# Merge weights arranged by the host in reading order, and the MLP weight copies moved into later tiles

## The chip, the cores and the metric

One Trainium2 chip, all 8 cores. Each core runs the same program on its own share of the batch (one latent sequence of 4096 tokens and four prompts of 256 tokens) and exchanges nothing with the others. The metric is device time in microseconds (us) of the slowest core. Engine names are those of the profile: PE (TensorE matmul), PEld (its weight load), DVE (VectorE), ACT (ScalarE), POOL (GpSimd), SP (SyncE, which here only issues transfers; SPq in the rows).

## The reference

One transformer layer, cut to what matters here (`h` is the normed, modulated input):

```python
aq, ak, av, bq, bk, bv, ga, gb = split(h @ w_in)        # one input projection, 4352 columns
a_o = block attention over all keys (mixer A); b_o = neighbourhood attention (mixer B)
m = sigmoid(ga) * (a_o @ w_br_a) + sigmoid(gb) * (b_o @ w_br_b)
x = x + g1 * (m @ w_out)                                 # "merge"
x = x + g2 * squared_relu(norm(x) @ w_mlp_in) @ w_mlp_out  # "MLP"
```

All weights arrive as float32 and are used as bf16 by TensorE.

## The kernel before

The program has three stages, one after the other, each with its own SBUF tiles.

**Projections** (`projections`, 0 to about 500 us) computes the q, k and v of all 5120 tokens and stores them, transposed, in DRAM (`QAd`, `QBd`, `KTBd`, `LBd`, `HT1`).

**Mixers** (`mixers`, about 500 to 2700 us) is written as a list of units `flat`, in the order in which all engines walk through it. A unit is one block of 128 keys against one block of queries: PE computes scores (`front`), ACT takes the exponential into `PT`, PE multiplies with the values (`back`, two units later). Tiles are numbered `qi`: 0 to 3 are the prompts (16 units each, 256 queries), 4 to 11 are the latent tiles (180 units each, 512 queries). After the last unit of each head pair DVE runs `finalize`: four copies out of PSUM, a reciprocal and a multiplication into `AOA` or `AOB`. Before its first `finalize` DVE halves the gate rows `G1` (L1262), and so waits for their load (`G<-GM`). A tile's first write to `AOA` or `AOB` waits until the store of the tile before has landed. During the latent tiles the merge of an earlier tile is done in pieces between the units, at places set by the table `place`: pieces c = 0 to 31 are gates and branch products with the weights `wF` (block F = c // 4 of eight, L1206), pieces 32 to 39 multiply with `wOUT`. In latent tile 4, block F = 2 is used first at unit 38.

**MLP** (`mlp`, from about 2700 us) loads all of `W1` and `W2` as bf16 and runs 20 blocks of 256 tokens.

Only POOL issues transfers that change the type, on queue q0 (software_dynamic in the rows). At the start of mixers POOL issues all copies of weights to bf16: `wFd`, the merge weights in reading order, from `w_in`, `w_br_a` and `w_br_b`; `wOUTd`; the bias table `BT` into SBUF; the context values into `LB`; then `W1d` and `W2d` for the MLP. After that come its additions for the merge, `merged` (L1063) and `residual` (L1069). SP issues all plain loads and stores, on queue q1 (hardware_dynamic), in the order of its own loop: at the start of mixers `QA`, `QB`, two pairs of `KTB` and `LB`, and then the two halves of the gate `G1`. Before the first load of `wF` SP waits for the `wFd` copies; `mlp` waits for those of `W1d` and `W2d`.

Of the kernel before, what the change touches and what calls it, by code (L numbers as in the profile page):

```python
# [62 lines left out]
def build():  # L63
    nc = bass.Bass("TRN2", target_bir_lowering=False)

    def din(name, shape, dt=F32):
        return nc.dram_tensor(name, list(shape), dt, kind="ExternalInput").ap()
# [18 lines left out]
    w_in = din("w_in", [1024, 4352])  # L86
    qg = din("qg", [64])
    kg = din("kg", [64])
    btab = din("btab", [128, 8 * 23 * 64])
    w_br_a = din("w_br_a", [512, 1024])  # L90
    w_br_b = din("w_br_b", [512, 1024])
    w_out = din("w_out", [1024, 1024])
    w1 = din("w1", [1024, 4096])
    w2 = din("w2", [4096, 1024])
# [17 lines left out]
    wFd = dscr("wFd", [8, 128, 24, 128], BF16)  # L112
    wOUTd = dscr("wOUTd", [128, 8, 1024], BF16)
    W1d = dscr("W1d", [128, 8, 4096], BF16)
    W2d = dscr("W2d", [128, 32, 1024], BF16)
# [26 lines left out]
    wv = w_in.rearrange("(c p) n -> p c n", p=128)  # L142
# [620 lines left out]
    def mixers():  # L763
# [55 lines left out]
        with ExitStack() as st:  # L819
# [67 lines left out]
            def sp(e):  # L887
# [70 lines left out]
                for n in range(N):  # L958
                    qi = flat[n][0]
                    r = n - begin[qi]  # L960
                    g = qi - 4
                    if qi < 4:
                        if r == 0 and qi >= 1:
                            load_qb(qi)
                        if r == 4 and qi >= 1:
                            store_b(qi - 1)
                        if r == 8:
                            load_qa(qi + 1)
                        if r == 12:
                            store_a(qi)  # L970
                        if r == 2 and qi == 3:
                            load_merge(0)
                            e.wait_ge(s_cast["f"], 16 * 40)
                            load_wf(0)
                            load_wf(1)
                        if r == 14 and qi == 3:
                            e.wait_ge(s_cast["out"], 16)
                            e.dma_start(out=wOUT[:, :, :], in_=wOUTd[:, :, :]).then_inc(s_wo, 16)
                        continue
                    if r == 0:  # L980
                        load_qb(qi)
                    if r == 3 and g >= 1:
                        store_x1(g - 1, 3)
                    if r == 6:
                        store_b(qi - 1)
                    if r == 10:
                        for c in ((0, 1) if g == 0 else (g + 1,) if g < 7 else ()):
                            load_ring(c)
                    if r in (15, 51, 87, 123):
                        load_wf(8 * g + 2 * (r // 36) + 2)  # L990
                    if r in (35, 71, 107, 143):
                        load_wf(8 * g + 2 * (r // 36) + 3)
                    if r == 110:
                        load_x(g, 0)
                        load_x(g, 1)
                    if r == 146 and qi + 1 < nt:
                        load_qa(qi + 1)
                    if r == 148:
                        load_merge(g + 1)
                    if r == 150:  # L1000
                        store_a(qi)
                    if r == 152:
                        store_x1(g, 0)
                        load_x(g, 2)
                    if r == 161:
                        store_x1(g, 1)
                        load_x(g, 3)
                    if r == 170:
                        store_x1(g, 2)
# [20 lines left out]

            def pool(e):
                for f in range(8):
                    cols = slice(2304 + f * 128, 2432 + f * 128)
                    e.dma_start(out=wFd[f, :, 0:8, :], in_=wv[:, :, cols]).then_inc(s_cast["f"], 16)
                    cols = slice(3328 + f * 128, 3456 + f * 128)
                    e.dma_start(out=wFd[f, :, 8:16, :], in_=wv[:, :, cols]).then_inc(s_cast["f"], 16)
                    cols = slice(f * 128, (f + 1) * 128)
                    for h in range(2):
                        e.dma_start(out=wFd[f, h * 64:(h + 1) * 64, 16:20, :],
                                    in_=w_br_a.rearrange("(g j p) n -> g p j n", g=2, j=4)[h][:, :, cols]  # L1040
                                    ).then_inc(s_cast["f"], 16)
                    e.dma_start(out=wFd[f, :, 20:24, :],
                                in_=w_br_b.rearrange("(c p) n -> p c n", p=128)[:, :, cols]).then_inc(s_cast["f"], 16)
                e.dma_start(out=wOUTd[:, :, :], in_=w_out.rearrange("(c p) n -> p c n", p=128)).then_inc(s_cast["out"], 16)
                e.dma_start(out=BT[:, :, :, :],
                            in_=btab.rearrange("p (h e q) -> p h e q", h=8, e=23)).then_inc(s_bt, 16)
                bview = cbv.rearrange("(t p) (j e d) -> p t j e d", p=128, j=4, e=2)
                for t in range(4):
                    for h in range(2):
                        e.dma_start(out=LB[:, t, :, 128 * h:128 * h + 64], in_=bview[:, t, :, h, :]).then_inc(s_cv, 16)  # L1050
                w1v = w1.rearrange("(c p) n -> p c n", p=128)
                w2v = w2.rearrange("(c p) n -> p c n", p=128)
                for q in range(4):
                    e.dma_start(out=W1d[:, :, q * 1024:(q + 1) * 1024],
                                in_=w1v[:, :, q * 1024:(q + 1) * 1024]).then_inc(s_cast["w1"], 16)
                for q in range(4):
                    e.dma_start(out=W2d[:, q * 8:(q + 1) * 8, :], in_=w2v[:, q * 8:(q + 1) * 8, :]).then_inc(s_cast["w2"], 16)

                def merged(g, f):
                    e.wait_ge(R.out["dve"], R.read((g, 4 * f + 3)))  # L1060
                    if g >= 1 and f == 0:
                        e.wait_ge(R.full, R.filled((g - 1, 39)))
                    e.tensor_tensor(out=MT[:, f, :], in0=mm2[0][:, :], in1=mm2[1][:, :], op=ALU.add).then_inc(s_mt, 1)  # L1063

                def residual(g, s, hh):
                    cols = slice(hh * 512, (hh + 1) * 512)
                    e.wait_ge(R.out["dve"], R.read((g, 32 + 2 * s + hh)))
                    e.wait_ge(s_x[s % 2], 16 * ((4 * g + s) // 2 + 1))
                    e.tensor_tensor(out=xt[s % 2][:, cols], in0=tt[hh][:, :], in1=xt[s % 2][:, cols],  # L1069
                                    op=ALU.add).then_inc(s_x1, 1)  # L1070

                def piece(g, c):
                    if c < 32 and c % 4 == 3 and (g, c) != (9, 3):
                        merged(g, c // 4)
                    if c >= 32:
                        residual(g, (c - 32) // 2, c % 2)
                    if (g, c) == (8, 39):
                        merged(9, 0)
                for n in range(N):
                    for g, c in place.get(n, ()):  # L1080
                        piece(g, c)
                for g, c in tail:
                    piece(g, c)
                e.wait_ge(s_bt, 16)
# [537 lines left out]
    return out  # L1622


def _bias_table(nat_bias):
    nb = nat_bias[0]
    kc = np.arange(64)[:, None]
    qc = np.arange(64)[None, :]
    cstart = np.clip(qc - 8, 0, 48)
    inwin = (kc >= cstart) & (kc < cstart + 16)  # L1630
    dc = np.clip(kc - qc + 15, 0, 30)
    tab = np.full((2, 64, 8, 23, 64), NEG, np.float32)

    def blk(d):
        g = nb[:, d, :][:, dc]
        return np.where(inwin[None], g, np.float32(NEG)).transpose(1, 0, 2)
    for slot, d in enumerate([1, 0, 3, 2, 5, 4, 7, 6, 9, 8, 11, 10, 13, 12, 3, None, 5, 4, 7, 6, 9, 8]):
        if d is None:
            tab[1, :, :, slot, :] = blk(3)
            continue  # L1640
        tab[0, :, :, slot, :] = blk(d)
        tab[1, :, :, slot, :] = blk(d + 1)
    tab[0, :, :, 22, :] = blk(10)
    return np.ascontiguousarray(tab.reshape(128, 8 * 23 * 64))
# [5 lines left out]
def make_in_maps(x_prompt, x_sample, cache_a_k, cache_a_v, cache_b_k, cache_b_v, c, c_ctx,  # L1650
# [6 lines left out]
        "w_mod": f(w_mod)[0], "b_mod": f(b_mod)[0], "n1": f(norm1_g)[0], "n2": f(norm2_g)[0],  # L1657
        "w_in": f(w_in)[0], "qg": f(q_norm_g)[0],
        "kg": f(k_norm_g)[0], "btab": btab,
        "w_br_a": f(w_br_a)[0], "w_br_b": f(w_br_b)[0], "w_out": f(w_out)[0],  # L1660
        "w1": f(w_mlp_in)[0], "w2": f(w_mlp_out)[0], "gf": f(final_norm_g),
        "ident": np.eye(128, dtype=np.float32), "rope": rope,
    }
# [35 lines left out]
```

## Time and profile before

| | us |
|---|---|
| median of 3 runs | 3915.55 (3914.37 to 3919.11) |
| profiled execution, its own time | 3912.55 |
| profiled execution, span of the slowest core (core 4) | 3910.6 |
| spans of the 8 cores | 3889.9 to 3910.6 |
| PE busy on core 4 | 3442.8 (88%) |

The views below are all of core 4. Times count from the start of its span. In a view of transfers, each queue's row gives the packets, the MB written and the time that the packets took as a share of 16 DMA engines over the stretch; packets of two queues can overlap, so that shares may add up to over 100%.

### The profile page before, as it was taken

The numbers are of one execution on the slowest core, as the hardware profiler recorded it, in microseconds if no ns is written. First come the engines' busy times: TensorE is split into PE (matmuls) and PEld (weight loads), VectorE is DVE, ScalarE is ACT, GpSimd is POOL, SyncE is SP. The second block draws the span as 40 slices with busy tenths as digits, with TensorE's granted clock in tenths as the row PEclk, the third lists the DMA queues.
The fourth block names the chain that finished last, engine by engine and source line by source line (L and its number), as shares of the span: only waits on it lengthen the run. The fifth ranks groups of instructions, "written<-read, shape, count | busy, mean of one in ns | idle before, by whom it ended". The sixth has DMA issues, their size and how long they took to land. (4 is left out here: it accounts for less than half of the span.)

```text
span 3910.6 us, 60926 instructions; the slowest of 8 cores (3889.9 to 3910.6 us)
## 1 busy us (share of the span) xinstructions
PE 3442.8 (88%) x20756; PEld 1649.2 (42%) x21052; DVE 1293.5 (33%) x1635; ACT 2026.8 (52%) x2805; POOL 962.8 (25%) x851
## 2 busy tenths in 40 slices
PE   2999933499999999999999999996699999999999
PEld 0444410123233232323323232343467667766765
DVE  1466656214223242422324142242123222222322
ACT  1555522477877878777787877731133223322321
POOL 2588831001010010100101010023133333333332
PEclk7999955799999999999999999998899999999999
DMA  9964389982122131212213021245411101100110
GB/s 151 225 179 152 131 123 145 162 118 87 52 90 68 44 106 41 95 55 87 71 44 106 33 95 49 77 143 166 147 41 44 39 28 44 44 33 33 60 44 22
DMA packets 152022, 339.42 MB, mean 87 GB/s; under 512 B 41464, under 2 KB 84088, under 8 KB 148400
## 3 DMA queue, kind: packets, MB, share of 16 engines
q1 hardware_dynamic: 92992, 288.71, 22.7%
q0 software_dynamic: 58736, 46.80, 10.3%
q8 instruction: 183, 3.00, 0.3%
q14 instruction: 111, 0.91, 0.1%
HBM read 290.99 MB, written 116.44 MB: 104 GB/s over the span
## 5 line engine op out<-in xcount | busy, mean ns | idle before, releaser
L1252 ACT ACTIVATE PT<-P 128x1024 bf16<-128x1024 f32 (+2 forms) x1504 | 1405.3, 1009 | 614.4 <-PE P L1104 577.8
L1159 PE MATMUL P<-PT,VA 128*128 128x512 bf16 x2240 | 680.8, 383 | 11.0 <-issue 10.1
L1483 PE MATMUL P<-h2d,W 128*128 128x256 bf16 x5120 | 565.7, 273 | 43.7 <-ACT rl L1540 36.5
L1496 PE MATMUL P<-W,UT 128*128 128x512 bf16 x2500 | 552.5, 379 | 3.2
L1540 ACT ACTIVATE rl<-P 128x512 f32<-128x512 f32 x320 | 189.2, 592 | 695.7 <-PE P L1483 636.0
L1483 PEld LDWEIGHTS P<-h2d,W 128*128 128x128 bf16 x5120 | 502.3, 98 | 108.0 <-issue 44.4
L1104 PE MATMUL P<-QA,KTA 64*128 64x512 bf16 x2304 | 451.2, 384 | 63.8 <-ACT PT L1252 62.1
L1063 POOL TENSOR_TENSOR MT<-mmA,mmB 128x512 bf16<-128x512 f32 x80 | 101.3, 1267 | 1533.3 <-DVE mmB L1294 1533.3
L1496 PEld LDWEIGHTS P<-W,UT 128*128 128x128 bf16 x2560 | 249.7, 98 | 293.3
L1104 PEld LDWEIGHTS P<-QA,KTA 64*128 64x128 bf16 x2304 | 124.4, 93 | 560.2 <-issue 558.9
L1206 PE MATMUL P<-hTm,wF 128*128 128x512 bf16 x1055 | 258.5, 384 | 32.3 <-DMA wF<-wFd 26.1
L1450 POOL TENSOR_TENSOR UT<-rl 128x512 bf16<-128x512 f32 x160 | 194.0, 1212 | 375.1 <-ACT rl L1540 375.1
L1294 DVE SCALAR_TENSOR_TENSOR mmB<-sg,P 128x512 f32<-128x512 f32 x80 | 55.0, 687 | 672.3 <-PE P L1206 672.3
L1278 DVE RECIPROCAL rs<-rs 128x512 f32<-128x512 f32 (+1 forms) x96 | 270.7, 2820 | 10.2 <-DVE oT L1276 0.5
L1581 DVE TENSOR_TENSOR UT<-rl 128x512 bf16<-128x512 f32 x160 | 144.1, 901 | 361.6 <-ACT rl L1540 296.6
L1159 PEld LDWEIGHTS P<-PT,VA 128*128 128x128 bf16 x2304 | 147.4, 97 | 270.1 <-issue 224.6
L1594 DVE TENSOR_TENSOR x<-P,G 128x512 f32<-128x512 f32 x80 | 55.3, 691 | 501.1 <-PE P L1496 501.1
L1458 POOL TENSOR_TENSOR x<-x,x1d 128x512 f32<-128x512 f32 x80 | 101.1, 1264 | 420.4 <-DVE x L1594 420.4
L1294 DVE SCALAR_TENSOR_TENSOR mmA<-sg,P 128x512 f32<-128x512 f32 x80 | 54.9, 687 | 422.1 <-PE P L1206 378.6
L1069 POOL TENSOR_TENSOR xm<-tt,xm 128x512 f32<-128x512 f32 x80 | 99.8, 1267 | 355.3 <-DVE tt L1302 342.1
L1159 PE MATMUL P<-PT,LB 128*128 128x512 bf16 (+1 forms) x320 | 96.3, 387 | 79.7 <-DVE oT L1276 79.7
L1206 PEld LDWEIGHTS P<-hTm,wF 128*128 128x128 bf16 x1088 | 96.6, 98 | 159.0 <-issue 62.7
(163 smaller groups left out, 3388.0 us busy)
## 6 DMA issues: line engine op xcount, KB each, us to landing
wF<-wFd SPq DMA_DIRECT2D x72, 768.0 KB, 4.3
X<-xm SPq DMA_DIRECT2D x40, 512.0 KB, 2.8
x1d<-X SPq DMA_DIRECT2D x20, 1024.0 KB, 4.9
p_xt<-xs SPq DMA_DIRECT2D x32, 512.0 KB, 4.0
xm<-xs SPq DMA_DIRECT2D x32, 512.0 KB, 4.3
ys<-x SPq DMA_DIRECT2D x32, 512.0 KB, 2.6
p_wm<-w_mod POOLq DMA_DIRECT2D x12, 1024.0 KB, 24.6
HT<-p_hT SPq DMA_DIRECT2D x10, 1024.0 KB, 6.0
```

The source lines that it names most:

```text
L1063: e.tensor_tensor(out=MT[:, f, :], in0=mm2[0][:, :], in1=mm2[1][:, :], op=ALU.add).then_inc(s_mt, 1)
L1104: mm = e.matmul(ps[s + h][:, 0:T], lhsT=K, rhs=Q[r, j, 0:T], start=True, stop=True, skip_group_check=True)
L1159: mm = e.matmul(bo[:, 0:T], lhsT=V, rhs=P[:, h, 0:T], start=first, stop=last, skip_group_check=True)
L1206: mm = e.matmul(b[:, :], lhsT=wF[k][:, w0 + i, :], rhs=x[:, i, :], start=i == 0, stop=i == n - 1, skip_group_check=True)
L1252: e.activation(out=PT[n % NPT][:, :, 0:w], in_=P8[:, s:s + 2, 0:w], func=AF.Exp).then_inc(s_exp, 1)
L1278: e.reciprocal(out=rs[:, 0:T], in_=rs[:, 0:T]).then_inc(s_rc, 1)
L1294: e.scalar_tensor_tensor(out=mm2[k][:, :], in0=sg[G % 2][:, :], scalar=1.0, in1=b[:, :], op0=ALU.add, op1=ALU.mult).then_inc(R.out["dve"], 1)
L1450: e.tensor_tensor(out=UT[:, fp * 2:fp * 2 + 2, :], in0=rv, in1=rv, op=ALU.mult).then_inc(s_ut["pool"], 1)
L1483: mm = e.matmul(ps[b][:, e2 * 256:(e2 + 1) * 256], lhsT=W1[:, c, f * 128:(f + 1) * 128], rhs=h2T[k][:, c, :], start=c == 0, stop=c == 7, s ...
L1496: mm = e.matmul(ps[b][:, :], lhsT=UT[:, f, s * 128:(s + 1) * 128], rhs=W2[:, f, hh * 512:(hh + 1) * 512], start=f == 0, stop=f == 31, skip ...
L1540: e.activation(out=rl[fp % 2][:, :], in_=ps[R.bank(("u", i, fp))][:, :], func=AF.Relu).then_inc(R.out["act"], 1)
L1581: e.tensor_tensor(out=UT[:, fp * 2:fp * 2 + 2, :], in0=rv, in1=rv, op=ALU.mult).then_inc(s_ut["dve"], 1)
```

## The change

The host now builds one array `w_fuse` of eight blocks, with the columns of `w_in`, `w_br_a` and `w_br_b` in the order in which the merge reads them. POOL's 40 copies into `wFd` become eight, each of one whole block. The eight copies of the MLP weights leave the start of mixers; one each is issued in latent tiles `qi` = 5 to 8 at units 40 and 100, in the order W1, W2, W1, W2. Each keeps its size of 2 MB as written.

```diff
-    w_br_a = din("w_br_a", [512, 1024])
-    w_br_b = din("w_br_b", [512, 1024])
+    w_fuse = din("w_fuse", [8, 128, 24, 128])
...
-                            e.wait_ge(s_cast["f"], 16 * 40)
+                            e.wait_ge(s_cast["f"], 16 * 8)
...
                 for f in range(8):
-                    cols = slice(2304 + f * 128, 2432 + f * 128)
-                    e.dma_start(out=wFd[f, :, 0:8, :], in_=wv[:, :, cols]).then_inc(s_cast["f"], 16)
...
-                    e.dma_start(out=wFd[f, :, 20:24, :],
-                                in_=w_br_b.rearrange("(c p) n -> p c n", p=128)[:, :, cols]).then_inc(s_cast["f"], 16)
+                    e.dma_start(out=wFd[f, :, :, :], in_=w_fuse[f, :, :, :]).then_inc(s_cast["f"], 16)
...
-                for q in range(4):
-                    e.dma_start(out=W1d[:, :, q * 1024:(q + 1) * 1024],
-                                in_=w1v[:, :, q * 1024:(q + 1) * 1024]).then_inc(s_cast["w1"], 16)
-                for q in range(4):
-                    e.dma_start(out=W2d[:, q * 8:(q + 1) * 8, :], in_=w2v[:, q * 8:(q + 1) * 8, :]).then_inc(s_cast["w2"], 16)
+                def cast_mlp(q):
+                    h = q // 2
+                    if q % 2 == 0:
+                        e.dma_start(out=W1d[:, :, h * 1024:(h + 1) * 1024],
+                                    in_=w1.rearrange("(c p) n -> p c n", p=128)[:, :, h * 1024:(h + 1) * 1024]
+                                    ).then_inc(s_cast["w1"], 16)
+                    else:
+                        e.dma_start(out=W2d[:, h * 8:(h + 1) * 8, :],
+                                    in_=w2.rearrange("(c p) n -> p c n", p=128)[:, h * 8:(h + 1) * 8, :]
+                                    ).then_inc(s_cast["w2"], 16)
...
                 for n in range(N):
                     for g, c in place.get(n, ()):
                         piece(g, c)
+                    qi = flat[n][0]
+                    if qi >= 5 and n - begin[qi] in (40, 100) and 2 * (qi - 5) + (n - begin[qi]) // 100 < 8:
+                        cast_mlp(2 * (qi - 5) + (n - begin[qi]) // 100)
...
+def _fused_weights(w_in, w_br_a, w_br_b):
+    ga = w_in[:, 2304:3328].reshape(8, 128, 8, 128)
+    gb = w_in[:, 3328:4352].reshape(8, 128, 8, 128)
+    ba = w_br_a.reshape(2, 4, 64, 8, 128).transpose(1, 0, 2, 3, 4).reshape(4, 128, 8, 128)
+    bb = w_br_b.reshape(4, 128, 8, 128)
+    return np.ascontiguousarray(np.concatenate([ga, gb, ba, bb], axis=0).transpose(2, 1, 0, 3))
```

On POOL at the start of mixers, before the change, one block of `wFd` takes the five copies of the first four rows; they stand eight times, and the last rows are what follows them:

```order
L1034 DMA wFd<-w_in 128x8x128
L1036 DMA wFd<-w_in 128x8x128
L1039 DMA wFd<-w_br_a 64x4x128 x2
L1042 DMA wFd<-w_br_b 128x4x128
...
L1044 DMA wOUTd<-w_out 1024x1x1024
L1045 DMA BT<-btab 128x11776
L1050 DMA LB<-cbv 128x4x64 x8
L1054 DMA W1d<-w 1024x1x1024 x4
L1057 DMA W2d<-w 128x8x1024 x4
L1063 TENSOR_TENSOR MT<-mmA,mmB 128x512 x8
```

At the same place in the changed kernel, and on to the first two copies for the MLP:

```order
L1032 DMA wFd<-w_fuse 32x12288 x8
L1033 DMA wOUTd<-w_out 1024x1x1024
L1034 DMA BT<-btab 128x11776
L1039 DMA LB<-cbv 128x4x64 x8
L1056 TENSOR_TENSOR MT<-mmA,mmB 128x512 x8
L1062 TENSOR_TENSOR xm<-tt,xm 128x512 x8
L1056 TENSOR_TENSOR MT<-mmA,mmB 128x512 x2
L1044 DMA W1d<-w 1024x1x1024
L1056 TENSOR_TENSOR MT<-mmA,mmB 128x512 x3
L1048 DMA W2d<-w 128x8x1024
```

A block is now both read and written as one piece of memory, and the transfer is built as 32 runs of 12288 elements where it was 3072 runs of 128; the MLP copies stand behind additions of the merge of a later tile.

On SP nothing moves; the loads at the start of mixers stand as they did (changed kernel):

```order
L891 DMA QA<-QAd 128x4x256
L897 DMA QB<-QBd 128x4x256
L951 DMA KTB<-KTBd 128x4x512
L952 DMA LB<-LBd 128x3072
L951 DMA KTB<-KTBd 128x4x512
L952 DMA LB<-LBd 128x3072
L955 DMA G_0<-GM 128x1024
L955 DMA G_1<-GM 128x1024
```

The two halves of the gate are still the last of eight loads.

## Rows read from the trace of the kernel before

**Rows 1.** The page: busy tenths and granted clock in 40 slices of 97.8 us

```profile
PE   2999933499999999999999999996699999999999
PEclk7999955799999999999999999998899999999999
DMA  9964389982122131212213021245411101100110
```

**Rows 2.** Stretches: span, busy us (x) per engine, PE clock, DMA share, GB/s

```profile
620.00:640.00 20.00, 3.57 (x16) 0.96 (x16) 6.46 (x10) 2.44 (x5) 0.00 (x0) 0.50 1.05 162
760.00:780.00 20.00, 0.00 (x0) 0.00 (x0) 4.22 (x3) 0.00 (x0) 0.00 (x0) 0.55 0.99 170
800.00:820.00 20.00, 19.16 (x87) 5.95 (x90) 1.37 (x2) 17.42 (x20) 1.27 (x1) 1.00 1.04 133
```

**Rows 3.** Waits of DVE, 500 to 900: us in total, times, longest

```profile
DVE AOB L1283 <- DMA AOBd<-AOB: 42.7, 2, 27.1
DVE G L1262 <- DMA G<-GM: 30.3, 1, 30.3
```

**Rows 4.** Waits of PE, 500 to 860

```profile
PE P L1206 <- DMA wF<-wFd: 26.1, 1, 26.1
```

**Rows 5.** Timeline of DVE: start us, us, instruction [idle before]

```profile
535.51 1.29 DVE L1262 TENSOR_SCALAR G<-G 128x1024 f32<-128x1024 f32 x2 [30.32 <-DMA G<-GM]
536.98 0.43 DVE L1273 COPY rs<-P 64x256 f32<-64x256 f32 x1 [0.17 <-DVE G L1262]
...
541.20 0.43 DVE L1273 COPY rs<-P 64x256 f32<-64x256 f32 x1
...
716.23 0.43 DVE L1283 TENSOR_TENSOR AOB<-oT,rs 128x256 bf16<-128x256 f32 x1
```

**Rows 6.** Timeline of SP: first and last load at the start of mixers

```profile
504.00 0.62 SPq L892 DMA_DIRECT2D QA<-QAd  x1
...
508.87 2.24 SPq L956 DMA_DIRECT2D G<-GM  x2
```

**Rows 7.** Timeline of SP: loads of QB, at the start of latent tiles 4, 5, 6

```profile
706.97 0.32 SPq L898 DMA_DIRECT2D QB<-QBd  x1
...
968.45 0.32 SPq L898 DMA_DIRECT2D QB<-QBd  x1
...
1198.20 0.32 SPq L898 DMA_DIRECT2D QB<-QBd  x1
```

**Rows 8.** Timeline of POOL: wait for room, then the last casts

```profile
571.77 0.88 POOL L1034 DMA_DIRECT2D wFd<-w_in  x1 [48.94 <-issue]
```

**Rows 9.** Transfers, 504 to 520: packets, MB, share of 16 engines

```profile
q1 hardware_dynamic: 2190, 2.44, 57.1%
q0 software_dynamic: 1893, 0.48, 34.6%
```

**Rows 10.** Transfers, 520 to 535

```profile
q1 hardware_dynamic: 498, 1.75, 64.5%
q0 software_dynamic: 2355, 0.58, 42.4%
```

**Rows 11.** Transfers, 625 to 630 (q0 copies the table BT)

```profile
DMA packets 71, 0.78 MB, mean 156 GB/s; under 512 B 1, under 2 KB 36, under 8 KB 39
q0 software_dynamic: 36, 0.76, 101.2%
q1 hardware_dynamic: 35, 0.02, 1.7%
```

**Rows 12.** Transfers, 720 to 760 (q0 copies W1 and W2)

```profile
q0 software_dynamic: 1470, 2.96, 65.5%
q1 hardware_dynamic: 1463, 3.39, 35.5%
```

**Rows 13.** Transfers, 790 to 800 (q0 alone, copies W2)

```profile
DMA packets 533, 1.09 MB, mean 109 GB/s; under 512 B 3, under 2 KB 3, under 8 KB 533
q0 software_dynamic: 533, 1.09, 104.4%
```

**Rows 14.** Transfers, 540 to 550 (q0 copies wFd)

```profile
q0 software_dynamic: 3751, 0.93, 113.1%
```

More of the change, by code:

```diff
@@ L1032, in pool @@
                 for f in range(8):
-                    cols = slice(2304 + f * 128, 2432 + f * 128)
-                    e.dma_start(out=wFd[f, :, 0:8, :], in_=wv[:, :, cols]).then_inc(s_cast["f"], 16)
[L1035 to L1041, printed above, removed]
-                    e.dma_start(out=wFd[f, :, 20:24, :],
-                                in_=w_br_b.rearrange("(c p) n -> p c n", p=128)[:, :, cols]).then_inc(s_cast["f"], 16)
+                    e.dma_start(out=wFd[f, :, :, :], in_=w_fuse[f, :, :, :]).then_inc(s_cast["f"], 16)
                 e.dma_start(out=wOUTd[:, :, :], in_=w_out.rearrange("(c p) n -> p c n", p=128)).then_inc(s_cast["out"], 16)
@@ L1050, in pool @@
                         e.dma_start(out=LB[:, t, :, 128 * h:128 * h + 64], in_=bview[:, t, :, h, :]).then_inc(s_cv, 16)
-                w1v = w1.rearrange("(c p) n -> p c n", p=128)
-                w2v = w2.rearrange("(c p) n -> p c n", p=128)
-                for q in range(4):
-                    e.dma_start(out=W1d[:, :, q * 1024:(q + 1) * 1024],
-                                in_=w1v[:, :, q * 1024:(q + 1) * 1024]).then_inc(s_cast["w1"], 16)
-                for q in range(4):
-                    e.dma_start(out=W2d[:, q * 8:(q + 1) * 8, :], in_=w2v[:, q * 8:(q + 1) * 8, :]).then_inc(s_cast["w2"], 16)
+                def cast_mlp(q):
[8 more added lines that the diff above has]
+                                    ).then_inc(s_cast["w2"], 16)
                 def merged(g, f):
@@ L1659, in make_in_maps @@
         "kg": f(k_norm_g)[0], "btab": btab,
-        "w_br_a": f(w_br_a)[0], "w_br_b": f(w_br_b)[0], "w_out": f(w_out)[0],
+        "w_fuse": _fused_weights(f(w_in)[0], f(w_br_a)[0], f(w_br_b)[0]), "w_out": f(w_out)[0],
         "w1": f(w_mlp_in)[0], "w2": f(w_mlp_out)[0], "gf": f(final_norm_g),
```

## The prediction

> **What bounds the kernel now.** I read the page's slices first [rows 1]. PE is at nine tenths or more nearly everywhere, so only slices where it isn't can give anything. The start and the passage to the MLP, near 2700 us, are not touched. What is left are slices 6 to 8, about 490 to 780 us, with PE at 3 to 4 tenths, its clock at 5 to 7 tenths and DMA at 8 to 9. The stretches [rows 2] show why a faster PE wouldn't help there: the DMA engines are at 0.99 to 1.05 of their time while PE, DVE and ACT stand still or nearly so. The waits say on which transfers: DVE 30.3 us for the gate `G<-GM` and 42.7 us for stores of `AOB` [rows 3], PE 26.1 us for a block of `wF` [rows 4]. The timeline of DVE [rows 5] gives the pace of the rest: from one `finalize` to the next 541.20 - 536.98 = 4.22 us, with PE waiting for it. The 32 of the prompts need 32 x 4.22 = 135.0 us; they took from 536.98 to 716.66, that is 179.7. So the prompts lose **44.7 us** to transfers. The starts of the latent tiles [rows 7] give the last part: tile 4 took 261.5 us, tile 5 took 229.75, so tile 4 loses 31.7. Of these some 3 are the slow prompt end that still runs past 706.97; **28.7 us** come from the late `wF` and the halved clock behind it.
>
> **What the change removes.** In these 200 us queue q0 holds 28.7 MB of copies, by their shapes as written; 16.8 of them are for the MLP, which starts 2000 us later. They go. What is left there is wFd 6.29 MB, wOUTd 2.10, BT 3.01 and LB 0.5, which at the rates below are gone after some 110 us. The late `AOB` store fell in the copy of BT and behind it in those of W1 [rows 2, 11], and the late `wF` in W1 and W2 [rows 12]. After the change both fall behind the last copy, in empty queues. I take back all 44.7 and 28.7, together 73.4 us. POOL's wait for room, 48.9 us [rows 8], goes too and is worth nothing: no engine waited for POOL there.
>
> **What it adds.** The same 6.29 MB now lie in long pieces, and all of the eight blocks, wOUTd and BT are issued within some 10 us, as nothing fills POOL's queue. The question is what that does to the loads ahead of the gate. The rows of transfers answer it. While q0 copied BT in pieces of 21 KB, q1 got 35 packets through for 36 of q0 and moved 0.02 MB in 5 us [rows 11]; with W1 in pieces of 2 KB it was 1463 for 1470 [rows 12]. The two queues take turns, one packet each, whatever the size. Before, the turns of q0 at the gate were cheap: 256 bytes each. Check: QA is issued at 504.0 [rows 6]; until 535 q1 took 0.571 x 16 + 0.645 x 15 = 18.8 us of every engine's time and q0 0.346 x 16 + 0.424 x 15 = 11.9 [rows 9, 10]; 504.0 + 18.8 + 11.9 = 534.7, and the gate's halving starts at 535.5. So the sum of both is the time of the gate, with 0.8 us over.
>
> After, q1 has the same (2190 + 498) / 16 = 168 packets per engine, of which QA's 32 are nearly out when q0 starts. q0's are few and long. Per engine: 8 x 32 / 16 = 16 of wFd, 1024 / 16 = 64 of wOUTd (rows of 2 KB), 128 / 16 = 8 of BT. That is 88, fewer than the 135 still ahead of the gate's last: **everything up to BT is served before the gate.** Its time:
> - wFd: a copy from DRAM to DRAM ran at 109 GB/s in pieces of 2 KB [rows 13] and at 93 in 256 bytes [rows 14]. BT, written to SBUF in long pieces, ran at 152 [rows 11]. Long pieces to DRAM are shown nowhere. Bounds: 6.29 / 109 = 57.7 us and 6.29 / 156 = 40.3 (at all that moved in [rows 11]). Size did little between the two DRAM rows, eightfold for a sixth, so I stay near them: 115 GB/s, 55 us.
> - wOUTd: 2.10 / 109 = 19.3 us. BT: 3.01 / 156 = 19.3 us.
> - LB: 135 - 88 = 47 small turns at 10 x 16 / 3767, 0.042 us each with that stretch's few others [rows 14], 2 us.
>
> Gate: 504.0 + 0.8 + 18.8 + 55 + 19.3 + 19.3 + 2 = 619.2, against 535.5: **83.7 us later.** DVE can't finalize without it, PE stops after the third score as it does now, and ACT behind it.
>
> The Trainium skill's page "DMA: Bandwidth & Descriptors", in its section "Anatomy of one DMA", fits a copy at 2.0 us plus its bytes over 436 GB/s; by its written bytes a block would take 3.8 us and eight 30, and the sum would end 25 us lower than mine. The W2 copies here ran at a quarter of that rate, 109 GB/s [rows 13], so the trace doesn't bear it out for casts from DRAM to DRAM, and the sum stays with the rows.
>
> **MLP copies in tiles 5 to 8.** Each is 2.10 MB, 19.3 us at 109 GB/s. I cost them at nothing: at 800 to 820 the same copies ran beside PE at 19.16 of 20 us [rows 2]. Turns of 2 KB cost a `wF` load of 8 packets per engine 8 x 0.3 = 2.4 us, and `wF` has some 19 units of about 1.3 us to land. POOL's next addition comes several units later. If that cover failed once, the price is another wait like the 26.1.
>
> **Sum.** +83.7 - 44.7 - 28.7 = +10.3. The profiled execution took 3912.55, so 3922.9; the median of the runs stands 3.0 above it, so about **3925 us**. With all bounds: wFd 40 to 58, and q1's 18.8 down to 13 if its loads overlap the long copies (shares over 100% show some overlap), so -10 to +13, from 3905 to 3929.
>
> **Rivals.**
> - **Both queues share by bytes, not by turns (faster).** Then the gate waits for some 4.2 MB of q0, as much as q1 moves (2.44 + 1.75): 504.8 + 18.8 + 4.2 / 115 = 560, 24.6 later, sum -49: **3867**. Against it: 0.76 MB to 0.02 in [rows 11]. For it: only one kind of long copy is in the trace, and that one went to SBUF.
> - **q1's small pieces go out in bundles (faster).** If a turn of q1 took a dozen pieces, its 135 would be about 11 turns, all beside the 16 of wFd: 504.8 + 18.8 + 11 / 16 x 55 = 561, 25.8 later, sum -47.6: **3868**. Against it: 35 to 36 and 1463 to 1470, pieces against pieces, one to one [rows 11, 12]. The Trainium skill has such a rule, in the page "DMA: Bandwidth & Descriptors", section "Queues, rings and completion order": an engine changes queues only between packets, and a packet typically holds 9 to 17 descriptors. This trace agrees with the first half; its counts don't show the second.
> - **The long copies don't hold the gate at all (faster).** If q0 started behind the loads, the gate would land at 535 or before, and all 73.4 are gained: **3842**. Against it: q0 had 1893 packets through by 520 [rows 9].
> - **The cover in tiles 5 to 8 is thin (slower).** Two late `wF` or merge additions at 13 to 26 us on top of my sum: **3955**. For it: 26.1 happened once [rows 4]; against it, then q1 was backed up by other loads.
> - **No change**, as gain and loss are near each other: the sum passes zero where wFd takes 45 us, that is 140 GB/s, and at the 156 of BT [rows 11] it would be -4.4, or 3911. Both are inside my bounds.
>
> **How the numbers follow.** A measurement of this kernel tells about 0.2%, 7.8 us, from nothing. My mechanism (gate behind wFd, wOUTd and BT) 0.67: its range of 3905 to 3929, with 5 us on each side for other cores, splits into slower 0.38, same 0.27, faster 0.02. Sharing by bytes 0.09 and bundles 0.08, no hold 0.05: faster. Thin cover 0.05, slower. The rest, 0.06, is the same. Faster 0.24, same 0.33, slower 0.43. The range takes in the rivals of bytes and bundles and leaves out the no-hold case and most of the thin cover: 3865 to 3942.
>
> **What would show it.** Right: DVE's wait for `G<-GM` of 100 to 120 us instead of 30.3; BT landed before the gate; in 510 to 550 nearly as many packets of q1 as of q0, of 24 KB there; then 32 finalizes at 4.22 without a wait for `AOBd<-AOB`, 135 us in all; tile 4 at about 233 us; no `wF` wait; tiles 5 to 8 at 229.7. Wrong: a gate before 590 means turns or rates are other than I read; tiles 5 to 8 above 231 mean that the moved copies are not hidden.

## The result, and the profile after

The changed kernel is slower. Its median is 3930.3 us against 3915.6 (14 runs each); the ratio is 1.0035, with a 95% interval of 1.0025 to 1.0045, or about 14 us. Comparisons leave out executions in which one half of the chip ran at a lower clock, so a median over all runs can lie well above the runs that a ratio uses. The profiled execution took 3937.66 us, the slowest of those in the ratio, with a span of 3935.8 on core 4; it overstates the loss.

The page of the changed kernel, its slices of 98.4 us, beside [rows 1]:

```profile
PE   2999912599999999999999999996599999999999
PEclk7999955699999999999999999998799999999999
DMA  9965384412343334334213021245411101110110
```

The hole at slices 6 to 8 has another shape: PE at 1, 2, 5 instead of 3, 3, 4, then 9 at once. The waits of DVE from 490 to 900 us (total, times, longest), which answer to [rows 3], say what it is made of:

```profile
DVE G L1258 <- DMA G<-GM: 116.7, 1, 116.7
```

The gate's wait went from 30.3 to 116.7 us, and the waits for stores of `AOB`, 42.7 us before, are gone, as is PE's 26.1 for `wF` of [rows 4]. DVE's timeline, beside [rows 5]: the gate, the first copy, and the last multiplication of the prompts.

```profile
625.48 1.29 DVE L1258 TENSOR_SCALAR G<-G 128x1024 f32<-128x1024 f32 x2 [116.73 <-DMA G<-GM]
626.95 0.43 DVE L1269 COPY rs<-P 64x256 f32<-64x256 f32 x1 [0.17 <-DVE G L1258]
...
762.06 0.42 DVE L1279 TENSOR_TENSOR AOB<-oT,rs 128x256 bf16<-128x256 f32 x1
```

From 626.95 to 762.48 are 135.5 us for 32 finalizes: they now run without a break. SP's timeline, beside [rows 6, 7], with the first load, two loads that block SP itself, the gate, and the starts of tiles 4, 5 and 6:

```profile
507.56 0.62 SPq L891 DMA_DIRECT2D QA<-QAd  x1
508.23 0.62 SPq L897 DMA_DIRECT2D QB<-QBd  x1
...
511.41 18.70 SPq L951 DMA_DIRECT2D KTB<-KTBd  x1
530.45 41.60 SPq L952 DMA_DIRECT2D LB<-LBd  x1
572.11 5.80 SPq L955 DMA_DIRECT2D G<-GM  x2
...
752.80 0.32 SPq L897 DMA_DIRECT2D QB<-QBd  x1
...
986.15 0.32 SPq L897 DMA_DIRECT2D QB<-QBd  x1
...
1215.90 0.32 SPq L897 DMA_DIRECT2D QB<-QBd  x1
```

Two intervals sum it up, and the experiments are read by them. **Start to tile 4** (first `QB` load to that of tile 4) was 706.97 - 504.67 = 202.3 us and is 752.80 - 508.23 = 244.6. **Tile 4** was 261.5 and is 233.35; tile 5 is 229.75 as before. The balance on core 4 is +42.3 - 28.1 = +14.2. The medians of the eight cores, 202.3 to 243.3 and 259.4 to 233.4, give +15.0. The measured loss is 14. What the profiled pair differs by beyond that lies outside these two intervals: 3.6 us ahead of mixers, and some 6 in the load of the MLP weights, whose first stretch varies from 121 to 133 us among seven profiles of kernels that have it in common; I take both for scatter.

Last, q0 against q1. In the changed kernel from 520 to 525, when q0 copies `wFd`, and from 600 to 605, when it copies BT (packets, MB, share of 16 engines):

```profile
q0 software_dynamic: 22, 0.52, 91.2%
q1 hardware_dynamic: 21, 0.01, 1.0%
```

```profile
q0 software_dynamic: 38, 0.89, 99.4%
q1 hardware_dynamic: 37, 0.04, 3.0%
```

One packet each, as in [rows 11, 12]; q1 moves 0.01 MB in the first of these stretches. The count needs both queues to have work on an engine. From 510 to 550, the stretch named in the prediction, it is 744 of q1 to 256 of q0, because QA's 512 packets went out by 512, when q0 was only starting; from 520 to 550 it is 197 to 198. [Rows 10] look like an exception, with 2355 packets of q0 to 498 of q1. Cut at 530, where q1 begins to run dry on some engines while others still serve the gate, they agree as well; the kernel before, 520 to 530 and 530 to 535:

```profile
q1 hardware_dynamic: 430, 1.54, 80.4%
q0 software_dynamic: 435, 0.11, 14.7%
```

```profile
q0 software_dynamic: 1920, 0.48, 97.7%
q1 hardware_dynamic: 68, 0.22, 32.6%
```

And in the changed kernel over the whole wait, 507 to 625:

```profile
q0 software_dynamic: 3283, 11.62, 81.7%
q1 hardware_dynamic: 2686, 4.19, 17.5%
```

The shares of 118 us are 96.4 and 20.7. Before the gate q0 has moved all of wFd, wOUTd and BT; BT landed at 615.0.

### The profile page after: what moved, and what is told of

The parts are those of the page before. It is cut to its first block and busy times, and to the rows that moved or that the text cites. A ratio compares the mean times of both kernels' runs of the same rounds, so it can differ in the third digit from the quotient of the medians.

```text
span 3935.8 us, 60894 instructions; the slowest of 8 cores (3907.4 to 3935.8 us)
## 1 busy us (share of the span) xinstructions
PE 3444.2 (88%) x20756; PEld 1650.1 (42%) x21052; DVE 1293.9 (33%) x1635; ACT 2026.6 (51%) x2805; POOL 938.0 (24%) x819
## 5 line engine op out<-in xcount | busy, mean ns | idle before, releaser
L1155 PE MATMUL P<-PT,VA 128*128 128x512 bf16 x2240 | 680.4, 383 | 11.1 <-issue 10.1
L1479 PE MATMUL P<-h2d,W 128*128 128x256 bf16 x5120 | 568.0, 274 | 47.1 <-ACT rl L1536 36.4
L1155 PE MATMUL P<-PT,VAp 128*128 128x256 bf16 x64 | 19.1, 401 | 145.6 <-DVE oT L1272 145.6
```

The lines of the kernel that those rows point to most:

```text
L1155: mm = e.matmul(bo[:, 0:T], lhsT=V, rhs=P[:, h, 0:T], start=first, stop=last, skip_group_check=True)
L1479: mm = e.matmul(ps[b][:, e2 * 256:(e2 + 1) * 256], lhsT=W1[:, c, f * 128:(f + 1) * 128], rhs=h2T[k][:, c, :], start=c == 0, stop=c == 7, s ...
```

## The experiments

The theory: **turns**. The two queues take turns packet by packet, so a load in q1 with many small pieces waits for as many packets of q0, however long they are. The rival: **amount**. The gate waits for all that POOL could hand over at once, whatever its packets, since short copies held POOL up (48.9 us, [rows 8]) and long ones don't.

**1. The two parts apart.** The short copies with the MLP copies spread:

```diff
@@ kernel before @@
-                for q in range(4):
-                    e.dma_start(out=W1d[...
+ cast_mlp(...) in tiles 5 to 8, as in the change
```

> The kernel before with only the second part of the change: the 40 short copies into wFd stay, the eight MLP copies move into tiles 5 to 8. Theory of turns (q0 and q1 take turns packet by packet, so the size of q0's packets sets how long q1 waits): the gate lands as before, DVE's wait for it 28 to 33 us; the copies up to LB are those of before, so the 15.6 us wait for the AOB store in the BT copy stays, and the second of 27.1 and the wF wait of 26.1 with its slow clock go: 57 us less than before, near 3858. Rival theory of amount (the gate waits for all that POOL could hand over, whatever its packets): the same here, as POOL is still held up in the wFd copies. If the moved copies cost something in tiles 5 to 8, those tiles are longer than 229.7 us and the sum is above 3865.

Two runs, 3856 and 3858, against 3904. Start to tile 4 fell to 174.8 us on the slowest core, tile 4 to 233.7. More runs of the same kernel give an interval:

> The first experiment again (short copies into wFd, MLP copies spread), with more rounds, to get an interval for its ratio. From two undisturbed runs near 3857 against 3904: a ratio of 0.987 to 0.989.

Ratio **0.9864 (0.9840 to 0.9888)**, some 53 us faster; the first expectation was 57, and the second, 0.987 to 0.989, lies a little above the ratio but mostly inside its interval. DVE's wait for the gate, and PE's for QB, in the later profile:

```profile
DVE G L1268 <- DMA G<-GM: 27.7, 1, 27.7
```

```profile
PE P L1110 <- DMA QB<-QBd: 22.2, 1, 22.2
```

The gate comes as before, and one wait is left in the copy of BT. On four cores, this one among them, it falls on QB and is 19 to 23 us where 15.6 were expected for AOB; on the other four it is AOB's, at 10 to 12. The 6.6 us more on this core would cover the miss of 4.

The long copies with the MLP copies at the start:

```diff
@@ changed kernel @@
-                def cast_mlp(q): ...
+ the eight copies of W1 and W2 behind LB, as before
```

> The changed kernel with only the first part: eight long copies into wFd, the MLP copies back at the start of mixers behind LB. Turns: DVE's wait for the gate 115 to 120 us as in the changed kernel (+84 to +86 against before); then W1 and W2 are copied from about 630 to 790 us in packets of 2 KB: the AOB wait in BT goes (-17), the one of 27 stays about as it is, the wF wait goes because all copies end before unit 38 of tile 4 (-28.7): +39 against before, near 3955. Amount: nearly the same for the gate. If long copies alone were harmless, this would be at or below before.

Ratio 1.0211 (1.0135 to 1.0287), but from two runs that are far apart (3969.8 and 4003.7). In the higher one, which is the profiled one, cores 4 to 7 took 3990 to 4002 us and cores 0 to 3 took 3942 to 3963, so I read the lower: 65 us slower. The intervals, which lie early in the program and hardly differ between the two groups of cores, say +60 (below). The gate's wait was 109 to 117 us by core, at or a little under the 115 to 120 expected. The expectation of 3955 was too low: PE also waited for the small loads of the prompts, which I had costed at nothing beside packets of 2 KB. On core 1:

```profile
PE P L1094 <- DMA QA<-QAd: 28.3, 5, 13.4
PE P L1094 <- DMA QB<-QBd: 21.5, 3, 7.8
```

The longest wait for QA, 13.4, is for the very first load of the stage; PE has such a wait of 8 to 14 us in every run here but the one with the gate first, before and changed alike (8.6 and 10.6 on core 4), and it belongs to no copy. The other seven come to 36.4 us on core 1, where the kernel before had 29.0, and to 38.5 on core 4, where it had 8.2.

Medians of the eight cores, in us:

| | start to tile 4 | tile 4 |
|---|---|---|
| before | 202.3 | 259.4 |
| long copies alone | 288.3 | 233.4 |
| MLP copies spread alone | 170.4 | 233.1 |
| both (the change) | 243.3 | 233.4 |

So the first part alone loses 60 to 65, the second alone gains 53, and the change is what is left of a loss and a gain that are both several times its own size. They don't simply add up: the 26 us of tile 4 come back with either part alone and can be had only once, and in the stretch to tile 4 the two would add to +54.1 where both together give +41.0.

**2. The size of a packet.** Same bytes, same eight copies, all handed over at once; only a gap behind each row keeps the pieces apart.

```diff
@@ changed kernel @@
-    wFd = dscr("wFd", [8, 128, 24, 128], BF16)
+    wFd = dscr("wFd", [8, 128, 3, 1152], BF16)
-  e.dma_start(out=wFd[f, :, :, :], in_=w_fuse[f, :, :, :])
+  e.dma_start(out=wFd[f, :, :, 0:1024], in_=w_fuse[f, :, :, :])
```

> The changed kernel, but wFd is laid out with gaps (rows of 1152, of which 1024 are used), so that each of the eight copies is 384 runs of 2 KB instead of 32 of 24 KB; same bytes, same eight instructions, all handed over at once. The loads of wF read 2 KB runs too. Turns: per engine 192 turns of 2 KB for wFd, of which q1's 135 pieces meet 135 at 0.295 us each: gate at 504.8 + 18.8 + 40 = 564 on the clock of before, that is a wait of DVE of about 58 us instead of 116.7, and 55 us less than the changed kernel; BT is copied during the prompts, with up to 10 us of waits: near 3875. Amount: the gate wait stays at 110 us or more and the time at 3925 or more.

```profile
DVE G L1260 <- DMA G<-GM: 71.1, 1, 71.1
```

The cores show 63.8 to 71.1. Amount expected 110 or more, and falls. Turns expected 58: on core 5 q0 got 2796 packets through until 577, 175 per engine where I had counted 135:

```profile
q0 software_dynamic: 2796, 5.51, 66.9%
q1 hardware_dynamic: 2688, 4.19, 28.5%
```

The turns themselves hold: from 520 to 550 it is 1294 to 1297. Of the rest, 480 of q0's packets fall in the last 12 us, beside 70 of q1, when most engines had nothing left of q1 and the gate waited for the last ones. With the 48.8 us that q0 had (66.9% of 73), the sum gives 504.8 + 18.8 + 48.8 = 572.4, within 5 us of the 577.0 measured; that is a check of where the time went, and no forecast. The ratio is 0.9967 (0.9955 to 0.9979), 13 us faster than before, where 40 were expected. Beside the gate, PE waits for QA:

```profile
PE P L1102 <- DMA QA<-QAd: 27.6, 2, 16.5
```

The 16.5 lie in the copy of BT; the other 11.1 are the first load's. With runs of 6 KB (a single run, 3916.6 us, so no ratio):

```diff
@@ changed kernel @@
+    wFd = dscr("wFd", [8, 128, 3200], BF16)
```

> The changed kernel with a gap behind each row of wFd (3200 elements, 3072 used): each copy is 128 runs of 6 KB instead of 32 of 24 KB. Turns: per engine 64 of wFd, 64 of wOUTd and 8 of BT are 136, as many as q1 has ahead of the gate, so the gate still waits for nearly all of it: 105 to 118 us, against 71 measured with runs of 2 KB and 116.7 with 24 KB. If the wait grew evenly with the size of a run, it would be near 79.

```profile
DVE G L1260 <- DMA G<-GM: 101.5, 1, 101.5
```

By core 94.9 to 103.6, a little under the 105 to 118 of turns and far from an even growth (79). With the kernels before and changed this makes four sizes: 256 bytes 30.3 us, 2 KB 71.1, 6 KB 101.5, 24 KB 116.7. It climbs while q1's pieces run out before q0's do, and flattens once nearly everything of q0 goes first.

**3. What of q0 is ahead of the gate.** POOL waits for the gate after `wFd`:

```diff
@@ changed kernel @@
+                e.wait_ge(s_g1, 32)
                 e.dma_start(out=wOUTd[:, :, :], in_=w_out...
```

> The changed kernel, but POOL waits for the gate's landing between the eight long wFd copies and the copies of wOUT, BT and LB. Turns with the sum of the prediction: only wFd is then served ahead of the gate, so DVE's wait falls by what wOUT and BT took, from 116.7 to about 78 us. If q1 were held for another reason than the packets of q0 that are ahead, such as a cost of the long packets that lasts, the wait would stay above 100. The time: 38 us less for the gate, up to 20 us given back where BT is copied beside the prompts, so 3895 to 3912.

```profile
DVE G L1259 <- DMA G<-GM: 71.6, 1, 71.6
```

That is core 6; by core it is 66.3 to 73.4, on core 4 43 us less than its 116.7. The prediction's terms for wOUTd, BT and LB's small turns are 40.6, and the expectation said about 78. The rest, some 70, would be wFd and q1's own time. The whole kernel came out like before, 1.0005 (0.9971 to 1.0039), inside what was expected; a load of QA takes back 16.0 us in the copies that now run later.

**4. Is it the gate, or all that stands in the queue?** Gate loads first:

```diff
@@ changed kernel @@
+                for v in range(2): ... G1[v] ...
                 load_qa(0)
                 load_qb(0)
-                for v in range(2): ... G1[v] ...
```

> The changed kernel, with the two gate loads moved from last to first of SP's eight. If the gate as such is what counts, DVE's wait falls from 116.7 us to a few and most of the 84 us comes back. Turns: everything that is in q1 when the long packets start is held, so DVE gets its gate at once, PE runs the four head pairs of mixer A at most, and then waits some 90 us or more for QA, QB or the values in LB, which land near 620: at best 17 us less than the changed kernel.

This kernel has no ratio, since none of its three executions counts for one. I read core 4 of its profile, where tile 4 took 234.0 us as elsewhere. DVE had its gate after 7.7 us, and PE waited for others:

```profile
PE P L1100 <- DMA QA<-QAd: 72.0, 1, 72.0
PE P L1100 <- DMA LB<-LBd: 34.3, 1, 34.3
```

72.0 + 34.3 = 106.3 instead of 116.7. From the first QB load (502.10) to that of tile 4 (729.22) it took 227.1 us, 17.5 less than the changed kernel, as turns had it (at best 17). The loss isn't the gate's; it falls on whatever stands in q1. QA, which the changed kernel got out before q0 started, is now caught too.

**5. Copies behind the first loads.** With long copies:

```diff
@@ changed kernel @@
             def pool(e):
+                e.wait_ge(s_g1, 32)
```

> The changed kernel, long copies and all, but POOL waits for the gate's landing before it issues its first copy. Turns: the eight loads of SP run alone, gate wait 13 to 20 us; the 24 KB packets of wFd then run from about 527 to 585 and hold the 32 pieces of the next QA load, which the second prompt needs near 558: a new wait of PE of about 30 us, and up to 10 more in the BT copy. About 50 us less than before, near 3865. Amount or turns are not told apart here, but if waiting only moved the loss, the time would stay near 3930; without the new QA wait it would be 3835.

Ratio 0.9941 (0.9920 to 0.9963), 23 us faster than before; expected were 50. The gate takes 18.4 us, and the hold moves to the next loads, and is longer than the 30 and up to 10 that I had:

```profile
PE P L1101 <- DMA QA<-QAd: 51.7, 2, 41.4
PE P L1101 <- DMA QB<-QBd: 19.9, 1, 19.9
```

With short ones:

```diff
@@ short copies, MLP copies spread @@
             def pool(e):
+                e.wait_ge(s_g1, 32)
```

> The spread MLP copies with the 40 short copies into wFd (as in the first experiment), and POOL waits for the gate's landing before it copies. Turns: gate wait about 18 us; after it q0's packets are 256 bytes, 0.05 us a turn, so the QA load of the second prompt lands in a few us and the 41 us wait of the run with long copies behind the gate does not appear; one wait of 15 to 25 us stays in the BT copy. About 10 us less than the spread alone (the gate's gain), near 3847, 58 to 65 below the kernel before. Rival theory of amount: as much is copied beside the prompts as with long copies, so a wait of 40 us would appear for QA and the time would be near 3885.

Ratio **0.9830 (0.9806 to 0.9854)**, 66 us faster than before. The same wait of POOL and the same bytes; the pieces of wFd are smaller, in 40 copies as before:

```profile
DVE G L1269 <- DMA G<-GM: 17.8, 1, 17.8
```

```profile
PE P L1111 <- DMA QA<-QAd: 31.2, 2, 20.5
```

The 41.4 is gone, as turns has it; start to tile 4 is 163.0 us against 201.3 with the long copies. The 20.5 lies in the copy of BT.

**6. The last long packets.** BT in eight copies by head:

```diff
@@ the run before @@
-                e.dma_start(out=BT[:, :, :, :], ...
+                for h in range(8):
+                    e.dma_start(out=BT[:, h, :, :], ...
```

> As the run before, and the table BT is copied in eight pieces by head, runs of 2.9 KB instead of 23.5 KB, same bytes. Turns: the last long packets are gone, so the waits for QB, QA or AOB in the BT copy (15 to 25 us) go too: near 3828. Amount: the same as the run before within 5 us.

Inconclusive. The ratio is 0.9847 (0.9797 to 0.9897), and its times lie at 3835 to 3869 beside 3839 to 3847 of the run before. Start to tile 4 is 162.0 against 163.0 on core 6. One wait of 20.5 became three, on AOB, QB (5.6) and QA, and their sum didn't fall:

```profile
DVE AOB L1291 <- DMA AOBd<-AOB: 13.1, 1, 13.1
```

```profile
PE P L1112 <- DMA QA<-QAd: 12.4, 2, 9.2
```

QA's 9.2 is the stage's first load; the 3.2 left, with 5.6 and 13.1, make 21.9 us. The 15 to 25 us that I expected back did not come. What is left is no matter of BT's packets alone; whether it is LB's many pieces or the plain rate I haven't tried.

## Why the prediction came out as it did

Time and sign came out close: 3925 forecast, 3930.3 measured, slower the likeliest at 0.43. The median lies 1.3 us above the 3905 to 3929 that my mechanism was given, and inside the whole range. The miss of 5 us is a gate 2.7 later and gains 1.2 smaller than forecast, and the 1 us left is less than the runs scatter. By its steps:

- **The gate is held by turns.** Shown: one to one in counts with packets of 24 KB, four sizes, and three orders of issue. The check made for it in the prediction was weaker than it looks: the shares of the two queues add to 91.7% and 106.9% of [rows 9, 10], so their sum gives the length of the stretch whatever the order is. What carried the forecast was the count of what q0 has ahead of the gate. Its size was 83.7 us and the wait grew by 86.4. Within that, q1's own time was 20.7 us instead of 18.8, and wFd a little longer. While q0 had only wFd, 515 to 565, it moved

```profile
q0 software_dynamic: 336, 5.51, 99.4%
```

Over 50 us that is 110 GB/s, or 57 us for all of it, where I took 115 and 55. The upper speed, that of BT, never came.
- **Everything up to BT goes first.** Right in the sum; the count behind it was loose. Beside the 135 turns, q0 gets packets through on engines where q1 has nothing left or nothing yet, 175 in all with 2 KB runs. With 88 packets to serve it made no difference here, and made the expectation for 2 KB runs some 12 us too low.
- **What the prompts gain.** Predicted 44.7; start to tile 4 grew by 42.3 while the gate's wait grew by 86.4, so 44.1 came back.
- **What tile 4 gains.** Predicted 28.7, measured 28.1.
- **MLP copies in tiles 5 to 8 cost nothing.** Right, the thin cover didn't show: tiles 5 to 8, with two of the copies in each, took 229.75, 229.79, 230.04 and 229.55 us, all within 0.02 of before. From 1030 to 1050, in the first of them, PE had 18.8 of 20 us with DMA at 0.94:

```profile
1030.00:1050.00 20.00, 18.80 (x86) 5.76 (x88) 8.00 (x8) 15.61 (x18) 1.88 (x2) 1.00 0.94 124
```

- **The rivals.** Sharing by bytes would have put the gate near 560, bundles near 561; it came at 625.5. The packet counts of before spoke against both, and the four sizes bear them out. By an estimate from the fit in the Trainium skill's "DMA: Bandwidth & Descriptors", section "Anatomy of one DMA", eight blocks would have taken 30 us; at 57 the trace speaks against that fit for casts from DRAM to DRAM.

One small cost was misread, in an expectation and not in the sum. I costed small loads beside packets of 2 KB at nothing, and the run with the MLP copies at the start showed 38.5 us of such waits on core 4, against 8.2 before. The forecast didn't rest on it, as no such packets ran beside the prompts there.

## What to carry to other kernels

A queue of copies in the background is paid for by the turns that it takes between the pieces of the loads that someone waits for: count the packets of both queues per engine, take the smaller count, and multiply it by the time of one background packet. Making a copy's runs longer bought little speed here (93 to 110 GB/s from 256 bytes to 24 KB) and took the other queue's share away; if long copies must be, start them where no small load is waited for, and keep them out of the start of a stage. And when two edits arrive together, time each alone and don't expect the two to add up: here the second alone was worth 53 us, and the first hid it.

## What the runs showed of the hardware that I had not expected

- Casts from DRAM to DRAM ran at nearly one speed whatever the run length: 93 GB/s written at 256 bytes, 109 at 2 KB, 110 at 24 KB. To SBUF, long pieces ran at 152 and more. It looks as though writing to DRAM sets the rate; no run separates that.
- SP itself is held in issuing while q1 hardly moves: 18.7 and 41.6 us for two loads that took 0.7 and 1.1 us in the kernel before. What stands behind them in SP's program isn't even issued; the gate's two loads went out at 572.1 instead of 508.9.
